# Moving the split of the transposed attention weights later within a slot, on ScalarE and on VectorE

**Trace summary.** How to read it: one execution, slowest core, us unless ns; L and a number is a source line. 1 busy time by engine, 2 the same in 40 slices (tenths; PEclk the granted TensorE clock), 3 DMA queues, 4 the chain that set the end, 5 groups by cost and what they waited for, 6 DMA issues and landing times. The chain is left out here.

```text
span 3138.8 us, 47143 instructions
## 1 busy us (share of the span) xinstructions
PE 2990.2 (95%) x17166; PEld 2539.4 (81%) x17166; DVE 1882.2 (60%) x3481; ACT 1861.8 (59%) x3441; POOL 1109.5 (35%) x642
## 2 busy tenths in 40 slices
PE   8999999999779998999999999999999999999999
PEld 6877788877568888888887877777888888789998
DVE  3664646546456665656665776777757666643333
ACT  4443434443368875766765777777757767653443
POOL 0321513214135663333333332233333333335665
PEclk9999999999869999999999999999999999999999
DMA  6664745544565553333333333332343433333443
GB/s 199 182 200 155 213 134 165 175 131 121 157 192 169 173 188 124 114 118 121 102 104 109 115 95 124 98 100 86 100 131 129 141 121 110 107 119 122 137 144 111
DMA packets 316071, 426.65 MB, mean 136 GB/s; under 512 B 18289, under 2 KB 227202, under 8 KB 314818
## 3 DMA queue, kind: packets, MB, share of 16 engines
q1 hardware_dynamic: 315842, 423.64, 42.8%
HBM read 355.03 MB, written 68.55 MB: 135 GB/s over the span
## 5 line engine op out<-in xcount | busy, mean ns | idle before, releaser
L2009 POOL TENSOR_TENSOR st_ul<-st_ur,st_uh 128x1024 fp32r<-128x1024 f32 x180 | 431.3, 2417 | 803.6 <-ACT st_uh L1797 803.6
L2016 POOL TENSOR_TENSOR st_dl<-st_dr,st_dh 128x1024 fp32r<-128x1024 f32 x180 | 429.3, 2407 | 576.4 <-ACT st_dh L1807 576.4
L1903 DVE TENSOR_TENSOR st_wl<-st_tp,st_wh 128x512 fp32r<-128x512 f32 (+2 forms) x336 | 202.8, 604 | 336.2 <-ACT st_wh L1764 334.9
L1981 DVE TENSOR_TENSOR st_ya<-st_ya,st_dp 128x512 f32<-128x512 f32 x544 | 367.3, 681 | 58.8 <-PE st_dp L1697 57.3
L1891 DVE TENSOR_TENSOR_SCAN st_g<-st_z,st_g,st_a 128x511 f32<-128x511 f32 (+2 forms) x336 | 371.1, 1104 | 15.4 <-DVE st_g L1880 0.5
L536 PE MATMUL fr_pj<-fr_wl,fr_xh 128*128 128x512 f32 x816 | 332.9, 408 | 0.0
L1697 PE MATMUL st_dp<-st_dh,st_th 128*128 128x512 f32 x1020 | 329.9, 398 | 1.7 <-DVE st_ya L1981 1.7
L536 PE MATMUL fr_pj<-fr_wh,fr_xh 128*128 128x512 f32 x816 | 326.7, 400 | 3.5 <-DVE fr_xl L846 3.5
L1697 PE MATMUL st_dp<-st_dh,st_tl 128*128 128x512 f32 x1020 | 329.0, 397 | 0.0
L1697 PE MATMUL st_dp<-st_dl,st_th 128*128 128x512 f32 x1020 | 328.3, 396 | 0.0
L536 PE MATMUL fr_pj<-fr_wh,fr_xl 128*128 128x512 f32 x816 | 324.2, 397 | 0.0
(11 more groups left out here) (174 smaller groups left out, 6025.5 us busy)
## 6 DMA issues: line engine op xcount, KB each, us to landing
st_ur<-in_w_up SPq DMA_DIRECT2D x75, 1024.0 KB, 5.2
st_dr<-in_w_down SPq DMA_DIRECT2D x75, 1024.0 KB, 5.0
fr_wr<-in_w_in SPq DMA_DIRECT2D x96, 512.0 KB, 4.5
st_v<-v_split SPq DMA_DIRECT2D x72, 256.0 KB, 5.4
v_split<-fr_vs SPq DMA_DIRECT2D x21, 512.0 KB, 3.5
st_ur<-in_w_out SPq DMA_DIRECT2D x10, 1024.0 KB, 5.1
st_dr<-in_w_out SPq DMA_DIRECT2D x10, 1024.0 KB, 5.2
fr_xb<-in_x SPq DMA_DIRECT2D x17, 512.0 KB, 4.6
```

Of the source, the lines that this page charges most:

```text
L1903: dve.tensor_tensor(wl[:, 0:un.n, part], tp[:, 0:un.n * P].rearrange("p (c k) -> p c k", k=P), raw(wh[:, 0:un.n, part]), ALU.subtract).the ...
L1981: dve.tensor_tensor(part, part, dp[:, k % BANKS], ALU.add).then_inc(s_fd, 1)
L2009: pool.tensor_tensor(ul[:, c], ur[:, c], raw(uh[:, c]), ALU.subtract).then_inc(s_ul, 1)
L2016: pool.tensor_tensor(dl[:, k], dr[:, k], raw(dh[:, k]), ALU.subtract).then_inc(s_dl, 1)
```

**Starting point.**

| what | before |
|---|---|
| median of 3 runs | 3137.74 us (3136.58 to 3140.6) |
| the profiled execution | 3140.6 us, its span 3138.8 us |
| TensorE (PE) busy | 2990.2 us, 95% |
| VectorE (DVE) busy | 1882.2 us, 60% |
| ScalarE (ACT) busy | 1861.8 us, 59% |
| GpSimd (POOL) busy | 1109.5 us, 35% |
| ACT idle before wh (L1764), waiting for the transposes | 205.0 us |
| DVE idle before wl (L1903), waiting for wh | 334.9 us |
| DVE idle before the low half of a hidden block (L1968), waiting for ACT | 337.1 us |
| ACT idle before the first pass over a hidden block (L1839), waiting for PE | 176.6 us, 118 times |

**Reference program.**

```python
def sb_block(q, q_pos, k, v, k_pos):
    z = jnp.einsum('bqhd,bkhd->bhqk', q, k) * SB_HD ** -0.5
    mask = (k_pos[None, :] < q_pos[:, None])[None, None]
    log_beta = jax.nn.log_sigmoid(z)
    l = jnp.where(mask, jax.nn.log_sigmoid(-z), 0.0)
    c = lax.cumsum(l, axis=3, reverse=True) - l
    w = jnp.where(mask, jnp.exp(log_beta + c), 0.0)
    return jnp.einsum('bhqk,bkhd->bqhd', w, v)
...
def finish(x, o_gla, gate, o_sb, gla_norm_g, w_out, norm2_g, w_up, w_down):
...
    mix = jnp.concatenate([og, o_sb.reshape(B, T, SB_WIDTH)], axis=-1).astype(x.dtype)
    h = x + mix @ w_out
    u = rmsnorm(h, norm2_g).astype(x.dtype) @ w_up
    return h + jnp.square(jax.nn.relu(u)) @ w_down
```

**Modification.** Within a slot, ScalarE's copy wh of unit k-2 moves from the end of the first part to the start of the second: the streams of the first third now stand ahead of it. VectorE's wl of the same unit moves from the start of the first part to the end of the second: the streams of the first third and the subtraction of unit k now stand ahead of it. No operation is added or removed, and each engine's waits on the others stay the same.

```diff
@@ block.scalar
             def part0(u):
                 if u(0) is not None:
                     softplus(u(0))
+
+            def part1(u):
                 if u(2) is not None:
                     transposed(u(2))
-
-            def part1(u):
                 if u(1) is not None:
                     weights(u(1))
@@ block.vector
             def part0(u):
-                if u(2) is not None:
-                    transposed(u(2))
+                pass
 
             def part1(u):
                 if u(0) is not None:
                     negated_softplus(u(0))
+                if u(2) is not None:
+                    transposed(u(2))
 
             def part2(u):
                 if u(0) is not None:
```

**Estimate beforehand.** It took TensorE as the second phase's bound and summed its waits: 3138 us, less 15 us of waits for the scan, plus 18 us of waits for wl, gives 3141 us, range 3118 to 3168 us.

**After the run.** The kernel now needs 1.8% more time.

| | before | changed |
|---|---|---|
| median | 3139.17 us (3136.58 to 3144.84) | 3196.64 us (3195.81 to 3197.47) |
| ratio | | 1.018, 95% interval 1.0163 to 1.0198 |
| span of the profiled execution | 3138.8 us | 3197.2 us |

A forecast was written before the change was run, and what follows sets the result against it.

The forecast's parts named there:

- What bounds, and what the sum is made of: Second phase: TensorE bounds, busy 95% of the span; no work moves between engines, so the sum is one of waits.
- The gain: TensorE's logits wait for the scan, 30.3 us; the scan starts some 0.8 us sooner, about half comes back: -15 us.
- The cost: TensorE's waits for wl, 14.5 us in 18 waits, grow as wl comes later in every slot: +18 us.
- The mechanism of the cost: In about 40 hidden-block slots wh stands behind three ScalarE passes; TensorE waits some 0.6 us each: 24 us, partly hidden, +18.
- The strongest other way: wl keeps its slack in nearly all slots; earlier scan removes 25 us of waits against 5 us new: 3118 us.

**Why the prediction was wrong.**

The main cause: the changed order puts wl (VectorE's low half of the transposed weights) behind a one-column subtraction on VectorE that stands up to 2.24 us while a GpSimd subtraction of 1024 columns is running, and TensorE needs wl. The kernel went from 3139.17 to 3196.64 us, 1.8% slower. With that one instruction moved behind wl, and all else as changed, it took 3150.27 us, 0.22% above its own base of 3143.26 us. With GpSimd's subtractions cut to 8 columns in both orders the change cost 7.8 us (3092.1 to 3099.93 us).

- **What bounds, and what the sum is made of: right in the main.** The prediction took TensorE as the bound and counted only its waits: fewer for the scan, more for wl. The measured balance of these two is +54.4 us of the 57 us. That it comes so close is in part luck: TensorE's idle time in all grew by 46.5 us, and 11.9 us are longer busy time, at a granted clock of 0.973 instead of 0.977, which the prediction put at nothing.
- **The gain: right, somewhat larger.** The waits of the logits for the scan were to fall by 15 us of 30. They fell by 22.6 us, to 7.7 us.
- **The cost: the term that failed.** The waits for wl were to grow by 18 us, and grew by 77.0 us, from 14.5 to 91.5 us. The prediction counted what now stands ahead of wl as 0.28 us of subtraction beside wl's own 0.69 us, taken from one slot with a small first unit, in which a memset stands in the place of the one-column subtraction. It put that subtraction at nothing; its median is 0.16 us, and its 200 calls took 94.4 us before the change. At 0.16 us they would be 32 us, so 62 us of stalls were in the profile's finer groups before the change. Of the 91.5 us of waits for wl after the change, 65.4 us (43 of 72 waits) come right behind a wl that had a stalled call within the four instructions ahead of it. Where each of these waits is charged with no more than the stall ahead of it, the stalls make at most 56 us of the 65.4. Before the change none of the 18 waits for wl had such a call ahead.
- **The mechanism of the cost: named wrongly.** It was put down to hidden blocks (tiles of the activations between w_up and w_down) that stand ahead of ScalarE's copy wh, for which wl waits, in some 40 slots. With only VectorE's wl moved and ScalarE untouched, the kernel still took 3190.12 us, 1.5% above its base. After the change only 14 waits of TensorE for wl, 11.4 us, come from a wl that VectorE had itself been idle for. Without the stalls (GpSimd's subtractions cut) the changed order had 25.4 us more waits for wl than the old one, not far from the 18 us; whether hidden blocks make them was not tested, so that nearness may be luck.
- **Why the stalls grew, from 62 to 119 us.** They grew as VectorE came to run close behind ScalarE's ln. Before, wl held VectorE back: it stood 334.9 us for wh, and the large subtraction (of all the unit's columns, just ahead of the one-column one) waited for ln only 10 us. A case of that kind, in the kernel before:

```profile
1998.91 0.56 DVE L1903 TENSOR_TENSOR st_wl<-st_tp,st_wh 128x384 fp32r<-128x384 f32 x1 [1.35 <-ACT st_wh L1764]
```

```profile
2000.76 0.16 DVE L1884 TENSOR_TENSOR st_g<-st_ssum,st_a 128x1 f32<-128x1 f32 x1
```

There GpSimd's pair ran from 1995.82 to 2000.60, and the one-column subtraction came 0.16 us after its end. After the change VectorE waits for ln itself, in 125 places (138.6 us). In 55 of the 79 stalled calls the one-column subtraction now starts 1.44 to 1.45 us after ln's start; before, none of the 55 did. In 49 of these, ln had started 0.55 or 1.18 us after the end of a weight split on ScalarE, and the split's first half starts GpSimd's pair of subtractions. So the call falls among them, most often into the second of the pair (59 of 79): in the changed kernel one such call, at 1993.70, took 1.85 us, to the end of the pair. That this is why stalls grew is read from such places and not tested by itself. With wl moved ahead of it (3150.27 us) the one-column subtraction took 104.8 us, against 150.9 us, in nearly as many stalled calls (77), each 0.57 us shorter at the mean, which fits a start later by one wl (0.60 us at the mean).
- **The shared access of VectorE and GpSimd.** The one-column subtraction has both inputs in SBUF, the memory of the operands. It stands to the end of GpSimd's running instruction (1995.55 and 1995.54 us in the case above, within 0.03 us in all 79), and with GpSimd's instructions in quarters its 200 calls took 71.4 us, with 8 columns 31.9 us, which is 0.16 us a call. The large subtraction next to it, which reads the logits z from PSUM, the memory that TensorE writes to, kept 0.69 us while GpSimd ran, and the one-column operation behind the scan, which reads z too, took 0.158 us at most. The Trainium skill, in "SBUF — State Buffer", section "Who interferes with whom", says that a VectorE instruction with two SBUF inputs contends with a GpSimd instruction that reads SBUF, and that whichever is issued first holds the shared ports for its whole length while the other is blocked. The traces agree where GpSimd came first: one column of VectorE stood for up to 2.24 us of a 2.41 us instruction.
- **The strongest other way: fell.** It was a faster kernel of 3118 us, as wl would come early enough even in its new place. In the changed order with GpSimd's subtractions cut, the waits for wl were still 25 us above those in the old order, so it did not, even without stalls.

**What to carry to other kernels.**

Before an instruction is moved, look at the ones it will stand behind by their mean as well as their median: a tiny operation with a mean three times its median (472 against 160 ns here) can be one that waits inside. Here it was a VectorE operation with both inputs in SBUF beside long GpSimd work; keep such a one behind whatever TensorE needs next, or make GpSimd's instructions short. One instruction of one column, moved behind wl, took the slowdown from 1.8% to 0.22%, some 50 us of 57. And idle time is not always lost: when VectorE no longer stood for wh, it reached this instruction while GpSimd was busy more often (79 stalled calls instead of 55).

**What the runs showed of the hardware that was not expected.**

- A VectorE subtraction of 128 x 1 elements with both inputs in SBUF, 0.16 us when alone, takes up to 2.26 us while GpSimd subtracts 128 x 1024 elements (2.4 us). One of the same size with an input in PSUM took 0.158 us at most. The profile books the stall as VectorE's busy time, not as a wait.
- GpSimd's quarter instructions (256 columns) take 0.747 us each, 2.99 us for four, against 2.41 us in one piece. They still made the changed kernel some 39 us faster (from 1.018 to 1.0056 of the kernel before, each on its own chip: 3196.64 and 3161.11 us).
- The order with wl ahead of both subtractions, which lies between the old place and the changed one, is nearly as slow as the changed kernel, 3186.32 us (1.4% above its base), for another reason: VectorE stands 269.1 us for wh ahead of the scan, and the logits wait 49.5 us for the scan.
